# VectorE's and ScalarE's queues reordered in a one-layer decoder step; last down product over 8 banks; end without GpSimd arithmetic

**Trace summary.** One profiled execution on the slowest core, in us unless ns is written; L12 is line 12 of the kernel. 1 busy time (PEld: TensorE's weight loads), 2 busy tenths in 40 slices (PEclk: granted clock), 3 DMA queues, 4 the chain that ended last, 5 costly groups with the idle time before them and its releaser, 6 DMA issues.

```text
span 2234.8 us, 38282 instructions
## 1 busy us (share of the span) xinstructions
PE 2132.9 (95%) x13700; PEld 2023.1 (91%) x13700; DVE 1554.5 (70%) x2475; ACT 803.8 (36%) x1430; POOL 107.0 (5%) x160
## 2 busy tenths in 40 slices
PE   7899999999999899988989899999999999999895
PEld 7899999999999899856656799999999999999895
DVE  7866666776676766587887656776667677666657
ACT  7333223233322323145556434223322222333424
POOL 0000000000000000022232100000000000000002
PEclk9999999999999999999999999999999999999898
DMA  4111111111111331047455301111111111111202
GB/s 139 38 57 54 38 40 56 51 43 56 56 38 57 104 110 72 25 136 129 122 151 159 117 29 29 53 42 56 56 45 40 47 52 42 56 56 57 66 20 78
DMA packets 81830, 149.32 MB, mean 67 GB/s; under 512 B 14289, under 2 KB 36258, under 8 KB 81490
## 3 DMA queue, kind: packets, MB, share of 16 engines
q1 hardware_dynamic: 72338, 121.14, 18.1%
q0 software_dynamic: 8176, 25.54, 4.1%
q10 hardware_dynamic: 1232, 1.54, 0.2%
HBM read 137.76 MB, written 10.42 MB: 66 GB/s over the span
## 4 chain that ended last, share of the span: by engine, by line
PE 81%; DVE 11%; ACT 4%; issue 2%; DMA 1%; POOLq 0%; SPq 0%; DVEq 0%; POOL 0%; ACTq 0%
PE ps L628 24%; PE ps L629 24%; PE ps L630 24%; PE ps L800 2%; PE ps L882 2%; DVE cacc L2241 1%; DVE rstd L1757 1%; PE ps L896 1%; PE ps L907 1%; ACT sq L1146 1%; DVE stat L2300 1%; DVE sq L1748 1%; DVE n_lo L1778 1%; PE ps L815 1%; DVE n L1763 1%
## 5 line engine op out<-in xcount | busy, mean ns | idle before, releaser
L628 PE MATMUL ps<-n_hi,blo 128*128 128x352 f32 x1312 | 426.8, 325 | 15.6 <-DVE n_lo L2050 7.5
L630 PE MATMUL ps<-n_hi,bhi 128*128 128x352 f32 x1312 | 422.8, 322 | 0.0
L629 PE MATMUL ps<-n_lo,bhi 128*128 128x352 f32 x1312 | 422.8, 322 | 0.0
L628 PE MATMUL ps<-H,blo 128*128 128x352 f32 x1056 | 345.1, 327 | 14.1 <-DVE h L1904 9.3
L1904 DVE SCALAR_TENSOR_TENSOR h<-ps,h 128x352 f32<-128x352 f32 x528 | 267.5, 522 | 113.6 <-PE ps L630 109.2
L629 PE MATMUL ps<-L,bhi 128*128 128x352 f32 x1056 | 341.6, 323 | 0.0
L630 PE MATMUL ps<-H,bhi 128*128 128x352 f32 x1056 | 341.3, 323 | 0.0
L1191 ACT ACTIVATE bhi<-raw 128x512 fp32r<-128x512 f32 x264 | 164.6, 626 | 314.9 <-PE ps L630 313.1
L628 PEld LDWEIGHTS ps<-n_hi,blo 128*128 128x128 f32 x1312 | 247.9, 189 | 17.7 <-issue 16.2
L628 PE MATMUL ps<-n_hi,wlo 128*128 128x352 f32 x720 | 240.1, 333 | 9.1 <-DVE n_lo L2425 3.8
L629 PEld LDWEIGHTS ps<-n_lo,bhi 128*128 128x128 f32 x1312 | 248.6, 189 | 0.2
(11 more groups left out here) (223 smaller groups left out, 3309.1 us busy)
## 6 DMA issues: line engine op xcount, KB each, us to landing
raw<-in_ffw SPq DMA_DIRECT2D x264, 256.0 KB, 2.7
raw<-in_wstream SPq DMA_DIRECT2D x35, 512.0 KB, 3.6
tT<-in_cacheT SPq DMA_DIRECT2D x64, 144.0 KB, 3.2
tT<-in_cacheT POOLq DMA_DIRECT2D x64, 144.0 KB, 3.3
tN<-in_cache SPq DMA_DIRECT2D x64, 128.0 KB, 3.0
tN<-in_cache POOLq DMA_DIRECT2D x64, 128.0 KB, 3.2
hsave<-h POOLq DMA_DIRECT2D x3, 1408.0 KB, 6.1
h<-hsave SPq DMA_DIRECT2D x3, 1408.0 KB, 11.0
```

What stands on the lines that cost most here:

```text
L628: nc.tensor.matmul(out, w_l, x_h, start=first, stop=False, skip_group_check=onto)
L629: nc.tensor.matmul(out, w_h, x_l, start=False, stop=False, skip_group_check=onto)
L630: return nc.tensor.matmul(out, w_h, x_h, start=False, stop=last, skip_group_check=onto)
```

**Starting point.**

- median of 3 runs (lowest, highest): 2237.2 us (2234.8, 2241.3)
- profiled execution: its time, its span: 2236.4 us, 2234.8 us
- TensorE matmuls busy: 2132.9 us (95%)
- VectorE, ScalarE, GpSimd busy: 1554.5 us (70%), 803.8 us (36%), 107.0 us (5%)
- mean granted clock of TensorE: 0.982
- VectorE addition of 128x352 in the end stage, at 2220.29 us: 0.53 us
- VectorE idle ahead of the scaling at 54.69 us, until ScalarE's SiLU: 3.65 us
- one tile of the per-layer part on TensorE (30 matmuls): 4.8 us

**Task.**

```python
def layer(h, p, prm, ...):
    h = h + 0.5 * swiglu(rmsnorm(h, g_ff1), w1_gate, w1_up, w1_down)
    mix = token_mix(rmsnorm(h, g_mix), ...)      # n @ w_in, attention and convolution, @ w_o
    h = h + mix
    h = h + 0.5 * swiglu(rmsnorm(h, g_ff2), w2_gate, w2_up, w2_down)
    gate = sigmoid(rmsnorm(h, g_ple) @ w_pg + b_pg)
    return h + gate * (p @ w_pp)                 # per-layer part
y = rmsnorm(layer(...))                          # final norm
```

**Modification.** The order of VectorE's and ScalarE's instructions is changed at four places, together with the waits that go with it. In the first group, `silu`, `scale_again` and the second gate's first block come earlier; the low part of T1, T4 and the first hidden rows come later, and T3 is counted ahead of T2. The last down product takes its banks from `last_bank` (all eight) and waits for the addition that frees that bank; behind the first exit the normalised rows are made in two halves. In the per-layer part two sums of squares are asked for one tile later, and the final norm's squares are taken in halves. At the end VectorE does the multiplications that GpSimd did; GpSimd only issues the DMAs.

```diff
-T_USED = ("T2", "T3", "T1", "T4")
+T_USED = ("T3", "T2", "T1", "T4")
+LAST_FREE = ([*range(14), 16, 14, 15, *range(17, 25)], [*range(16), 17, 18, 19, 16, *range(20, 25)])
+def last_bank(f, q, y):
+    other = q % 8 >= 4 if q < 16 else q in (range(20, 24), range(17, 21))[f]
+    return (q - (q > 16)) % 4 if other else 4 + (y + q) % 4
+def last_freed(f, q, y):
+    before = [p for p in range(q) if last_bank(f, p, y) == last_bank(f, q, y)]
+    return LAST_FREE[f].index(before[-1]) + 1 if before else q + 1 - 4
...
 # SyncE: last block's output
-        for i in (0, 2, 1, 3):
-            if i < 2:
-                sp.wait_ge(n32_ready, NRB + 1 + i + 1)
-            else:
-                sp.wait_ge(y_scaled, i)
+        for i in range(4):
+            sp.wait_ge(n32_ready, NRB + 1 + i + 1)
...
 # GpSimd: end
-        nc.gpsimd.tensor_tensor(y_mid, y_mid, rstd[:, 1:2, :].broadcast_to([P, KC, RB]), ALU.mult).then_inc(y_scaled, 1)
-        pool.wait_ge(y_scaled, 1)
-        pool.dma_start(yT[:, :, rows(1)], y_mid).then_inc(y_out, 16)
-        for i in (2, 3):
-            nc.gpsimd.tensor_tensor(y_last[i], y_last[i], rstd[:, NRB - 1:NRB, :].broadcast_to([P, 2, RB]), ALU.mult)\
+        for x in range(2):
+            pool.wait_ge(y_scaled, x + 1)
+            pool.dma_start(yT[:, KH * x:KH * (x + 1), rows(1)], y_mid[:, KH * x:KH * (x + 1), :]).then_inc(y_out, 16)
...
 # TensorE: down_last
-                    for o in range(KC):
-                        pe.wait_ge(one_free, y + 1)
-                        down_part(o, r, 0, y, d.slot)
-                        down_part(o, r, 1, y, d.slot).then_inc(one_ready, 1)
+                for q in range(DOWN + 1):
+                    b = last_bank(f, q, y)
+                    if LAST_FREE[f][max(last_freed(f, q, y), 1) - 1] == 2 * KC:
+                        pe.wait_ge(root, NRB * (norm + 1) + 1)
+                    else:
+                        pe.wait_ge(one_free, 4 + y + last_freed(f, q, y))
...
 # TensorE: input projection behind the first exit, per-layer part
-            pe.wait_ge(n_ready, KC * (NRB + r + 1))
+            if i:
+                pe.wait_ge(n_ready, KC * (NRB + r + 1))
-            contract(ps[:, 4 + y % 4, 0:RB], j % RING, r).then_inc(one_ready, 1)
+            contract(ps[:, 4 + y % 4, 0:RB], j % RING, r, norm=None if i else 1).then_inc(one_ready, 1)
...
-            if i in (1, 4):
-                norm_sum(3, 1 + i // 4, Y_PLE - 2 + i // 4)
+            if i in (2, 5):
+                norm_sum(3, 1 + i // 5, Y_PLE - 2 + i // 5)
...
 # ScalarE: first_up
+            silu(a, 4)
+            silu(a, 5)
+            consumed(a, 8)
+            raw_high(after, 0)
             operand_high(f, "T3")
             operand_high(f, "T1")
-            silu(a, 4)
-            silu(a, 5)
             operand_high(f, "T2")
-            operand_high(f, "T4")
-            hid(b, 0)
-            consumed(a, 8)
-            raw_high(after, 0)
             consumed(b, 5)
             raw_high(after, 1)
             consumed(b, 6)
             sum_high(after, 2)
+            operand_high(f, "T4")
             consumed(b, 7)
             sum_high(after, 3)
+            hid(b, 0)
...
 # VectorE: first_up
             up_tile(0)
+            scale_again(a, 2)
             operand_sum(f, "T3")
             up_tile(1)
             operand_sum(f, "T1")
-            scale_again(a, 2)
+            raw_low(after, 0)
             up_tile(2)
             operand_sum(f, "T2")
             operand_low(f, "T3")
             up_tile(3)
             operand_sum(f, "T4")
-            operand_low(f, "T1")
-            hid_low_part(b, 0)
             operand_low(f, "T2")
-            raw_low(after, 0)
             raw_low(after, 1)
             up_tile(4)
             sums_first(after)
+            operand_low(f, "T1")
             sum_low(after, 2)
             consumed(b, 7)
             sums_second(after)
+            up_tile(5)
+            sums_third(after)
             sum_low(after, 3)
             operand_low(f, "T4")
-            up_tile(5)
-            sums_third(after)
+            hid_low_part(b, 0)
...
 # VectorE: first exit
-        norm_scale(1, 0, y + 2 * KC, G_MIX)
...
+        for c in range(KC):
+            if c == KH:
+                add_last(0, y, 14, 2 * KC)
+            last = nc.vector.scalar_tensor_tensor(out=n32[:, c, :], in0=h[:, c, rows(0)], ...)
+            if c == KH - 1:
+                last.then_inc(n32_half, 1)
...
 # VectorE: end
+            if i == 22:
+                middle(0)
         last_add(KC - 2, sq[:, 0, :], sq_half)
         ve.wait_ge(one_ready, Y_PLE + 2)
         last_add(KC - 1, red[:, :], sq_summed)
+        middle(1)
         norm_recip(4, 2)
-        for c in range(4):
-            last = nc.vector.scalar_tensor_tensor(out=y_last[c // 2][:, c % 2, :], in0=h[:, c, rows(NRB - 1)], ...)
+        for x in range(4):
+            ve.wait_ge(y_gained, (2, 4, KC + 6, KC + 8)[x])
+            nc.vector.tensor_tensor(y_last[x], y_last[x], rstd[:, NRB - 1:NRB, :].broadcast_to([P, 2, RB]), ALU.mult)
```

More of the change, by code:

```diff
@@ L396, in program @@
     root = sem("root")
+    n32_half = sem("n32_half")
     n32_ready, n_high, n_ready = sem("n32_ready"), sem("n_high"), sem("n_ready")
@@ L607, in _ @@
         pool.dma_start(yT[:, :, rows(0)], n32[:, :, :]).then_inc(y_out, 16)
-        pool.wait_ge(y_gained, KC)
-        pool.wait_ge(one_free, 4 + Y_PLE + 2)
-        nc.gpsimd.tensor_tensor(y_mid, y_mid, rstd[:, 1:2, :].broadcast_to([P, KC, RB]), ALU.mult).then_inc(y_scaled, 1)
-        pool.wait_ge(y_scaled, 1)
-        pool.dma_start(yT[:, :, rows(1)], y_mid).then_inc(y_out, 16)
-        pool.wait_ge(one_free, 4 + Y_PLE + 3)
-        for i in (2, 3):
-            pool.wait_ge(y_gained, KC + 2 * (i - 1))
-            nc.gpsimd.tensor_tensor(y_last[i], y_last[i], rstd[:, NRB - 1:NRB, :].broadcast_to([P, 2, RB]), ALU.mult)\
-                .then_inc(y_scaled, 1)
-        pool.wait_ge(y_out, 16 * (NRB - 1))
+        for x in range(2):
+            pool.wait_ge(y_scaled, x + 1)
+            pool.dma_start(yT[:, KH * x:KH * (x + 1), rows(1)], y_mid[:, KH * x:KH * (x + 1), :]).then_inc(y_out, 16)
+        pool.wait_ge(y_out, 16 * NRB)
         pool.wait_ge(y_tail, 16 * len(y_last))
@@ L770, in down_last @@
                 pe.wait_ge(blk_ready, d.m + 4)
[L771 to L775, removed]
-                    for o in range(KC):
-                        pe.wait_ge(one_free, y + 1)
-                        down_part(o, r, 0, y, d.slot)
-                        down_part(o, r, 1, y, d.slot).then_inc(one_ready, 1)
-                        y += 1
+                for q in range(DOWN + 1):
[4 more added lines that the diff above has]
+                        pe.wait_ge(one_free, 4 + y + last_freed(f, q, y))
+                    if q == 2 * KC:
+                        pe.wait_ge(sq_summed, NRB * (norm + 1) + 1)
+                        nc.tensor.matmul(bank(b), ones[:, :], red[:, :], start=True, stop=True).then_inc(one_ready, 1)
+                        continue
+                    r, o = divmod(q - (q > 2 * KC), KC)
+                    if o == 0:
+                        pe.wait_ge(hid_ready, 3 * GROUPS * (f + 1) - NRB + r + 1)
+                    for x in range(2):
+                        w = slice(o % 4 * P, (o % 4 + 1) * P)
+                        k = (d.slot + 2 * (o // 4) + x) % BLKS
+                        ins = split_product(bank(b), bhi[k][:, w], blo[k][:, w], H[:, x, rows(r)], L[:, x, rows(r)],
+                                            x == 0, x == 1)
+                    ins.then_inc(one_ready, 1)
             plain_unit(gate_at(f, None, 0))
@@ L1059, in _ @@
             pe.wait_ge(w_split, N_WIN + j + 1)
-            pe.wait_ge(n_ready, KC * (NRB + r + 1))
-            pe.wait_ge(one_free, y + 1)
-            contract(ps[:, 4 + y % 4, 0:RB], j % RING, r).then_inc(one_ready, 1)
+            if i:
+                pe.wait_ge(n_ready, KC * (NRB + r + 1))
+            pe.wait_ge(one_free, y + 1 if i > 2 else y - 3)
+            contract(ps[:, 4 + y % 4, 0:RB], j % RING, r, norm=None if i else 1).then_inc(one_ready, 1)
         for c in range(CC):
@@ L1119, in _ @@
             pe.wait_ge(pair_free, t + 1)
+            if i < 2:
+                pe.wait_ge(one_free, 4 + Y_PLE - (9, 6)[i])
             pe.wait_ge(n_ready, KC * (3 * NRB + r + 1))
@@ L1372, in _ @@
         norm_root(0, y + 2 * KC)
-        squares(1, 1, one_free, 4 + y + 2 * KC)
-        norm_high(0)
+        squares(1, 1, one_free, 4 + y + 2 * KC + 1)
+        for x in range(2):
+            c = slice(KH * x, KH * (x + 1))
+            act.wait_ge(n32_half if x == 0 else n32_ready, 1)
+            nc.scalar.activation(n_hi[:, c, rows(0)], n32[:, c, :], ACT.Copy).then_inc(n_high, KH)
         act.wait_ge(one_free, 4 + Y_WIN)
@@ L1685, in gained, with half_squares @@
                 .then_inc(y_gained, 1)
+        def half_squares(r, x):
+            sq_half_c = slice(KH * x, KH * (x + 1))
```

(80 more changed lines are left out.)

**Predicted.** TensorE was taken to bound the kernel, with only its idle time to win: 10, 8, 4 and 7 us sum to 29 us, less 2 for waits that reappear, giving 2210 us; range 2200 to 2222 us.

**Outcome.** The kernel now needs 1.8% less time.

The changed kernel takes 2196.3 us (median of 4 runs, 2194.0 to 2199.7) against 2236.0 us before in the same comparison: a ratio of 0.9818, 95% interval 0.9806 to 0.9831, or 39.7 us less. The prediction was 2210 us with a range of 2200 to 2222 us; the time fell further.

A forecast was written before the change was run, and what follows sets the result against it.

The forecast's parts named there:

- TensorE's busy time was put at nothing: Whole kernel: TensorE, busy for 95% of the span, keeps its products unchanged; only its idle time can be won.
- 10 us in the first groups: First groups of both feed-forward parts: earlier SiLU, scaling and second gate's first block win 10 of 12.0 us of waits.
- 8 at the exits: Exits: eight banks take most of the waits for VectorE's additions and a reciprocal, winning 8 of 12.9 us.
- 4 in the per-layer part: Per-layer part: two sums asked for one tile later and the third's squares started earlier win 4 of 6.5 us.
- 7 at the end: End: without the GpSimd multiply's 5.9 us delay, and with last outputs scaled two chunks at a time, 7 us won.
- waits that reappear: Whole kernel: 2 us taken off the summed gain because some removed waits would come back.
- 7.4 us for a weight block: First groups, both feed-forward parts: TensorE waits 7.4 us for the low half of the second gate's first block.
- 4.6 us for a bank: First groups, both feed-forward parts: TensorE waits 4.6 us for ScalarE to empty a bank.
- VectorE's idle stretch of 3.65 us ahead of the scaling: First groups: VectorE keeps its work but loses this idle stretch of 3.65 us.
- The first exit behaved as forecast: First exit: normalisation stays a chain through VectorE and ScalarE, so TensorE only moves its wait; no separate size given.
- The GpSimd multiply: End: it stretches a small VectorE addition from 0.53 to 6.40 us, a 5.9 us delay within TensorE's 9.8 us wait.

**Why the prediction was wrong.**

The direction was right; the sum was too small. The main cause of the 39.7 us is that TensorE no longer stands and then runs slow behind VectorE's and ScalarE's queues in the first groups and at the second exit: 16.1 and 10.0 us of the 40.3 us between the profiled executions. With the first groups' order put back alone the kernel took 2214.0 us instead of 2196.3, with the second exit put back alone 2204.5 us.

**The step that failed: TensorE's busy time was put at nothing.** The prediction said that the change leaves TensorE's products alone, and added up idle time only: 10 us in the first groups, 8 at the exits, 4 in the per-layer part, 7 at the end, 29 us in all. The idle time that went is 29.1 us. The sum came out, but the agreement to a tenth is luck: by place it is 12.0, 8.2, 1.0 and 7.2 us, and 0.7 us elsewhere. What was missing is TensorE's busy time, which fell by 11.2 us: 4.1 in the first groups, 4.1 at the second exit, 1.9 in the rest of the per-layer part, 1.1 elsewhere. In the kernel before, TensorE stood for 4.1 us until 67.2 us; from 67 to 71 us its granted clock averaged 0.57, and 14 matmuls ran where 27 run at full clock. At the second exit it was 0.60 and 0.65 in two stretches. Windows of TensorE in the kernel before (length, busy time, matmuls, granted clock, DMA share, GB/s):

```profile
67.00:71.00 4.00, 3.77 (x14) 0.57 0.00 0
71.00:75.00 4.00, 4.00 (x27) 1.00 0.02 4
...
2064.00:2068.00 4.00, 4.00 (x18) 0.60 0.00 0
...
2076.00:2083.00 7.00, 7.00 (x31) 0.65 0.26 77
```

In the changed kernel the clock is 1.00 there, at the second exit as well (2020 to 2056 us):

```profile
67.00:71.00 4.00, 4.00 (x27) 1.00 0.41 131
```

The granted clock has two levels here, 1.2 and 2.4 GHz, and the lower one comes behind some of the waits. The Trainium skill says in "TensorE: Matmul & The Clock Gate", section "What's actually happening", that a monitor of how busy the array was chooses between the two levels. The trace agrees in that the 0.57 came behind the wait of 4.1 us; the monitor itself shows in no run here.

With these 11.2 us the sum would have given about 2197 us (an estimate: 2237.2 less 29 and 11.2), close to the 2196.3 measured. The range of 2200 to 2222 us failed by the same omission. The prediction also took off 2 us for waits that reappear. One did reappear, at the start of the per-layer part, and it is counted in the 29.1 us.

**First groups, counted at 10 us, measured at 16.1 us.** 12.0 us of idle time went, all of it, and 4.1 us of slow matmuls. The prediction also read the two waits as terms that add up, 7.4 us for a weight block and 4.6 us for a bank. They are two places at which one late queue is met. In the kernel before, ScalarE emptied the bank at 78.8 us, behind a block that waited for VectorE's sums:

```profile
76.43 0.63 ACT L1197 ACTIVATE bhi<-bsum 128x512 fp32r<-128x512 f32 x1 [3.33 <-DVE bsum L1856]
...
78.33 0.44 ACT L1202 ACTIVATE G<-ps 128x352 f32<-128x352 f32 x1
```

TensorE went on at 78.82 us, and an earlier end of its first wait changed nothing in that. With the weight block's two parts alone moved early in the kernel before, the first wait fell to 0.8 us, the second grew to 6.9 us, and the kernel took 2238.9 us, no less than before. With 24 added matmuls in the first wait of the kernel before, which kept the clock up behind it, the second wait grew from 2.2 to 3.7 us and the kernel took 2237.7 us. The change shortens the queue itself: in the changed kernel ScalarE empties the bank at 69.7 us and TensorE reads on at 70.05 us, 0.3 us later, without a wait:

```profile
69.28 0.44 ACT L1220 ACTIVATE G<-ps 128x352 f32<-128x352 f32 x1
```

VectorE's idle stretch of 3.65 us ahead of the scaling is part of that: with the SiLU and the scaling behind it put late again in the changed kernel, TensorE waited 3.1 and 2.3 us and the kernel took 2206.6 us. The rest should lie in the other moves, above all in what is put off (T4, the hidden rows); no run shows it by itself.

**Exits at 8 us and per-layer part at 4 us, measured at 15.5 us together.** The first exit behaved as forecast: TensorE's wait moved, and 2.9 us were won; it was not put back by itself. The second exit was mis-sized for the clock: 10.0 us, 5.9 of it idle and 4.1 in slower matmuls. With that exit put back alone the kernel took 2204.5 us, 8.2 us more, and the exit 7.6 us more, 5.9 idle and 1.8 in slower matmuls; so some 2 of the 10.0 us are scatter of the clock in the kernel before. The per-layer part then gives back 3.3 us at its start. There TensorE waits 5.2 us for the first tile's gate, which stands in VectorE's queue behind a weight's split and a sum of squares; the split itself came late, since the weight's high part had waited 2.2 us for its DMA. In the rest of the part 5.9 us are won, 4.0 of it idle: the waits for the sums of squares there fell from 4.6 to 0.6 us. This part was not put back by itself either.

**End at 7 us, measured at 7.2 us.** The GpSimd multiply was the right cause of the slow VectorE addition, 6.40 us instead of 0.53. With the multiply of the middle rows put back on GpSimd, in halves, the last sum came 1.5 us later: two additions lost 3.0 us, and VectorE was spared 1.6 us of multiplication at the same time. The remaining 1.5 us of the 40.3 stand in stretches that the change doesn't touch.

**What to carry to other kernels.**

Two waits of one engine close behind each other may be one late queue met twice: find what sets the end of the last one before adding them up, because removing the first only makes the second longer. If a wait of TensorE is removed altogether, look in the trace for slow matmuls behind it, and count them as well as the wait. When equally many instructions run in both traces, compare the end of the same one in each: this splits the difference by stage, and into idle and busy time.

**What the hardware showed.**

Not every VectorE instruction beside a GpSimd multiply was slowed. With the middle rows' multiply put back on GpSimd in halves, the addition that reads both inputs from SBUF (`h<-h,gu`) was held until the multiply had ended (2179.03 against 2178.65 us, 2183.36 against 2182.97 us), while the product with one input from PSUM (`gu<-gu,ps`) ran beside it in 0.52 us. The Trainium skill's "GPSIMD Engine Reference", section "8. Key points", names VectorE instructions with two SBUF inputs as those that contend; the trace agrees, and shows that this addition of 0.53 us ends about 0.4 us after GpSimd's instruction. A longer instruction ended later. In the attention stage of the changed kernel two subtractions with SBUF inputs alone (`wlo<-raw,whi`, 128x1024, 1.22 us each elsewhere) took 2.55 and 3.55 us beside GpSimd's operations and ended 1.1 us after them. So here the held instruction seems to take nearly its own time once GpSimd is done.

How long TensorE stood did not by itself tell whether half clock followed: with the SiLU late again in the changed kernel, the clock was 1.00 behind a wait of 3.1 us and 0.68 behind one of 2.3 us. What decides it is left open.
